# Differential attention: value products in 64-row halves of the keys, in three phases of bank pairs

**Profile.** The page is one execution under the profiler, slowest core; times in us unless marked ns, Lnnn a source line. Parts: engine busy times, 40 slices in busy tenths (PEclk is TensorE's granted clock), DMA queues, the critical chain, the costliest instruction groups (busy, mean ns, idle before and its releaser), DMA issues.

```text
span 3071.8 us, 58540 instructions; the slowest of 8 cores (3057.7 to 3071.8 us)
## 1 busy us (share of the span) xinstructions
PE 2860.0 (93%) x20944; PEld 1592.4 (52%) x20944; DVE 1326.2 (43%) x2381; ACT 1288.6 (42%) x1753; POOL 572.9 (19%) x946
## 2 busy tenths in 40 slices
PE   5899989889999999999978999898899999999998
PEld 3345545555444448448443554455554444584583
DVE  4755435554336221222776553454543352212237
ACT  4255567885223110221462555688842231102124
POOL 4600011121101110111365000112211021011113
PEclk9999999999999999999999999999999999999999
DMA  8332321121434775565455223202014357646632
GB/s 176 76 83 53 72 27 29 29 41 29 42 40 110 94 102 66 77 84 80 139 146 123 54 51 56 41 29 40 17 34 38 47 129 93 95 61 83 91 54 110
DMA packets 262457, 218.25 MB, mean 71 GB/s; under 512 B 65570, under 2 KB 235554, under 8 KB 262180
## 3 DMA queue, kind: packets, MB, share of 16 engines
q0 software_dynamic: 230240, 113.00, 29.8%
q1 hardware_dynamic: 31940, 101.52, 10.4%
HBM read 290.77 MB, written 33.55 MB: 106 GB/s over the span
## 4 chain that ended last, share of the span: by engine, by line
PE 81%; DVE 7%; ACT 4%; issue 4%; DMA 2%; POOL 1%; DVEq 0%; ACTq 0%; POOLq 0%; SPq 0%
PE ps L470 58%; PE ps L712 7%; PE ps L687 4%; PE ps L637 3%; ACT pt L953 2%; PE ps L535 2%; PE ps L659 2%; PE ps L592 1%; DMA wslot<-w_ukv_v 1%; PE ps L458 1%; PE ps L514 1%; ACT pt L951 1%; DVE odf L1239 1%; DVE onm L1225 1%; DVE onm L1241 1%
## 5 line engine op out<-in xcount | busy, mean ns | idle before, releaser
L470 PE MATMUL ps<-h2T,wslot 128*128 128x512 bf16 x2816 | 612.7, 379 | 0.0
L953 ACT ACTIVATE pt<-ps 128x1024 bf16<-128x1024 f32 (+1 forms) x576 | 528.9, 982 | 117.0 <-PE ps L687 115.6
L470 PEld LDWEIGHTS ps<-h2T,wslot 128*128 128x128 bf16 x2816 | 274.3, 98 | 325.2
L470 PE MATMUL ps<-hT,wslot 128*128 128x512 bf16 x1792 | 414.3, 380 | 4.1 <-DVE QT L1151 3.6
L951 ACT ACTIVATE pt<-ps 128x1024 bf16<-128x1024 f32 (+1 forms) x320 | 276.1, 896 | 227.4 <-PE ps L637 178.6
L995 ACT ACTIVATE sg<-ps 128x512 f32<-128x512 f32 x176 | 105.3, 598 | 634.6 <-PE ps L470 634.5
L712 PE MATMUL ps<-V,pt 128*128 128x129 bf16 x4352 | 330.1, 223 | 5.9 <-POOL pt L1544 4.9
L470 PE MATMUL ps<-wslot,hid 128*128 128x256 bf16 x2816 | 309.7, 273 | 0.0
L712 PEld LDWEIGHTS ps<-V,pt 128*128 128x128 bf16 x4352 | 252.6, 99 | 102.3 <-issue 95.7
L1307 DVE TENSOR_TENSOR hid<-ps,sg 128x512 bf16<-128x512 f32 x176 | 121.6, 691 | 419.4 <-PE ps L470 419.4
L470 PEld LDWEIGHTS ps<-wslot,hid 128*128 128x128 bf16 x2816 | 275.1, 98 | 32.5
(11 more groups left out here) (155 smaller groups left out, 3355.3 us busy)
## 6 DMA issues: line engine op xcount, KB each, us to landing
wslot<-w_ffn_gate POOLq DMA_DIRECT2D x44, 512.0 KB, 6.3
wslot<-w_ffn_up POOLq DMA_DIRECT2D x44, 512.0 KB, 8.1
wslot<-w_ffn_down POOLq DMA_DIRECT2D x16, 1408.0 KB, 12.2
xsA<-x SPq DMA_DIRECT2D x32, 512.0 KB, 8.8
xsD<-x SPq DMA_DIRECT2D x32, 512.0 KB, 3.6
y<-ys SPq DMA_DIRECT2D x32, 512.0 KB, 2.6
scr<-stg SPq DMA_DIRECT2D x24, 512.0 KB, 2.8
rtab<-rope_tabs SPq DMA_DIRECT2D x32, 256.0 KB, 4.0
```

Source lines behind the costliest of these rows:

```text
L470: ins = e.matmul(out, lhsT=lh, rhs=rh, start=i == 0, stop=i == n - 1)
L953: e.activation(out=p[:].rearrange("p (m q) -> p m q", m=2)[:, :, 0:w], in_=pair(r).rearrange("p (m q) -> p m q", m=2)[:, :, 0:w], func=AF.Exp,
```

**Old kernel.**

| | before |
|---|---|
| median of 3 runs | 3078.34 us (3072.16 to 3311.55) |
| the profiled execution | 3073.38 us |
| its span, slowest core | 3071.8 us (cores: 3057.7 to 3071.8) |
| granted TensorE clock, mean | 0.984 to 0.987 |
| PE busy | 2860.0 us, 93% |
| PEld (weight loads, beside PE) busy | 1592.4 us, 52% |
| ACT busy | 1288.6 us, 42% |
| value products L712 | 4352, 330.1 us busy, mean 223 ns |
| scores L687 | 1280 of 512 columns, 219.8 us busy, mean 355 ns |
| exponentials L953 | 576, 528.9 us busy, mean 982 ns |

**Computes.**

```python
a1 = masked_softmax(jnp.einsum('bhqd,bhkd->bhqk', qb1, k1).astype(jnp.float32) * scale, mask)
a2 = masked_softmax(jnp.einsum('bhqd,bhkd->bhqk', qb2, k2).astype(jnp.float32) * scale, mask)
w = (a1 - lam * a2).astype(v.dtype)
return jnp.einsum('bhqk,bhkd->bhqd', w, v)
```

**Change tried.** The 128 keys of a value product are split into rows 0 to 63 and 64 to 127. Each unit then takes two products of 64 rows, which must not write the same bank at the same time. The units are sorted by bank, and a step runs in three phases: in each, the upper half works on one bank and the lower half on another, alternately. Before the second and third phase TensorE waits for the last products of the phase before. Odd steps take the phases in the opposite order. In a round the first step's first phase is issued ahead of the scores, the other two behind them.

```diff
+        a_ph = sem("a_ph")
...
+                def halves(k, phases):
+                    h, qt, first, last, tiles = STD[k]
                     p = pt[k % 10]
+                    units = [[], [], []]
                     for kt, q0, col in tiles:
                         for m in range(2):
                             for qi in range(q0 // 128, 4):
-                                c0 = 512 * m + col + qi * 128 - q0
                                 n = 4 * m + qi
-                                ins = e.matmul(accd[:, n // 3, n % 3, :], lhsT=p[:, c0:c0 + 128],
-                                               rhs=Vd[h // 4][:, kt, h % 4, 0:129], start=kt == 0 and n % 3 == 0,
-                                               stop=True, skip_group_check=True)
-                    ins.then_inc(a_av, 1)
+                                units[n // 3].append((n, kt, 512 * m + col + qi * 128 - q0))
+                    order = ((0, 1), (2, 0), (1, 2)) if k % 2 == 0 else ((1, 2), (2, 0), (0, 1))
+                    for ph in phases:
+                        if ph:
+                            e.wait_ge(a_ph, 2 * (2 * (s * len(STD) + k) + ph))
+                        lists = [units[b] for b in order[ph]]
+                        for j in range(max(len(x) for x in lists)):
+                            for g in range(2):
+                                if j >= len(lists[g]):
+                                    continue
+                                n, kt, c0 = lists[g][j]
+                                rows = slice(64 * g, 64 * g + 64)
+                                fresh = kt == 0 and j == 0 and order[ph][g] not in [x for y in order[:ph] for x in y]
+                                ins = e.matmul(accd[:, n // 3, n % 3, :], lhsT=p[rows, c0:c0 + 128],
+                                               rhs=Vd[h // 4][rows, kt, h % 4, 0:129], start=fresh, stop=True,
+                                               skip_group_check=True)
+                                if ph < 2 and j == len(lists[g]) - 1:
+                                    ins.then_inc(a_ph, 1)
+                        if ph == 2:
+                            ins.then_inc(a_av, 1)
 
                 for begun, meets, _, small, _, _ in ORDD:
+                    for k in meets[:1]:
+                        meet(k)
+                        halves(k, (0,))
                     if begun is not None and begun >= 2:
                         score_d(s, begun)
                     for k in meets:
-                        meet(k)
+                        if k != meets[0]:
+                            meet(k)
+                            halves(k, (0,))
+                        halves(k, (1, 2))
```

**After the run.** Run time went up by 9.9%.

The changed kernel took 3378.66 us (median of 5 executions) beside 3073.84 us for the kernel before in the same session; the ratio is 1.0986, with a 95% interval of 1.0965 to 1.1008. It is 9.9% slower.

What follows compares the result with a forecast made beforehand. TensorE (52.2 of 60 us) and ScalarE (54.1) were both taken as nearly full. Switches -105, slots +30, third-phase waits +170 and second-phase waits +75 gave +170 us; idle time absorbs 55, leaving +115: 3190 us, range 3100 to 3270.

Steps and rivals of the forecast that it cites:

- a bare wait: Between phases of value products: TensorE waiting for its own last result, with nothing to hide it, costs about 0.30 us.
- a pair of half products: In the value products: upper and lower 64-row halves really run side by side, priced at 0.055 us a pair.
- switches between 64-row and 128-row operands: Between scores and value products: about 0.24 us per round goes in some 440 rounds, about -105 us.
- the wait ahead of the second phase: Within a step: mostly hidden by the scores, costing 0.05 to 0.1 us, except some 130 second meetings; +75 us in all.
- the waits ahead of the third phase: Within a step, before its last phase: bare in all 576 steps, +170 us.
- the bare ones ahead of the second: Second meetings of a round (groups of 16): the wait before the second phase is not hidden, some 130 times.
- nine slots of pairs: In each step's value products: phases hold 3, 3 and 3 pairs, nine slots for eight, 0.055 us x 576 steps, +30 us.
- TensorE's own sum: TensorE's work in the stage of the change: switches saved against uneven phases and waits added, +170 us.
- The step that failed: TensorE's clock in the stage of the change: the prediction as given has no term for it.
- The second failed step: In the stage of the change: TensorE's 13% idle time, waiting for ScalarE, should absorb about 55 us.
- the predicted 115: Whole kernel: the loss left of TensorE's +170 us after idle time absorbs about 55 us, +115 us.

**Why the prediction was wrong.**

The main cause of the result is the pair of waits in each of the 576 steps (a step is 128 keys against 512 queries of one head) by which TensorE waits for its own last products before it may go on in another bank, once ahead of the second and once ahead of the third of the step's three phases. With them taken away (upper rows always to one bank, lower rows always to the other two) and all else the same, the kernel took 3066.1 us; with them back, 3379.9 us; the kernel before takes 3074 us. The prediction named this cause and the direction, but said 3190 us, where 3378.7 us came, and its top was 3270. The loss, 307 us, lies wholly in the two stretches of the differential attention (the stages, from first to last value product, read on core 3); the figures below come from adding up the times from one matmul start to the next there.

**What a wait costs.** The prediction priced a bare wait (one with nothing to hide it) at 0.30 us, from a product's 0.22 us and 0.14 us to wake the engine. Measured: 0.365 us from the last start of a phase to the first of the next, of which 0.055 us would have gone by anyway, so 0.31 us, and the weight loads stand idle for 0.30 us. That held. The Trainium skill, on the page "TensorE: Matmul & The Clock Gate", section "Single matmul latency", puts a single product at (398 + N) / 2.4 ns. For N = 129 that makes an estimate of 220 ns; the trace agrees, with 217 to 220 ns for the 128-row products at full clock. The waits are there because, as "TensorEngine Tiling (Array Packing)" of the Trainium skill says under "Restrictions and Gotchas", row tiles may not use one PSUM bank at the same time and software must see to it; no run here let them.

**Do halves run side by side?** The prediction took a pair of half products, one on the upper and one on the lower 64 rows, at 0.055 us, by the scores of the diagonal. Measured 0.058 us. That held.

**How much TensorE gains from fewer switches.** The prediction took off 105 us for switches between 64-row and 128-row operands that go, and put back some 36 us where the wait ahead of the second phase stands behind the scores: -69 us. Measured -57 us. Going from products to scores fell from 0.182 to 0.036 us, but going from scores to products only from 0.301 to 0.291 us, as the wait for the first phase took the place of the switch. Without waits it was 0.16 us, so the switches themselves gave about 116 us and that wait took 0.13 us in each of 446 rounds, 58 us, where the prediction had put it at 0.05 to 0.1. With 128-row products the same wait cost nothing behind the scores (0.280 us with it, 0.284 without), as the switch was there anyway. On the switch itself, the Trainium skill says in "TensorEngine Tiling (Array Packing)", "Key Properties", that changing the tiling mode drains the engine. The traces show a price of about 0.1 us each way (scores to products 0.32 us with the switch and 0.22 without, products to scores 0.153 us where one product follows another in 0.058), and do not show whether it is a drain.

**The waits and uneven phases in sum.** The prediction had 170 us for the waits ahead of the third phase, 39 us for the bare ones ahead of the second, and 30 us for nine slots of pairs where eight products were: 239 us. Measured 253 us, of which 706 bare waits of 0.31 us (576 ahead of a third phase, 130 ahead of a second with no scores between) make 219 and leave 34 for the slots. So TensorE's own sum was +170 us in the prediction and about +196 us on the chip: the right mechanism, a little too small.

**The step that failed: what the waits do beside their own length.** The prediction had no term for the clock: it put a change of the clock at nothing, without a reason. In the stages of core 3 the engine ran 353 of 940 us at the lower of its two levels, 1.2 GHz instead of 2.4 GHz; before it was 27 of 633 us. What it did ahead of that, where the clock was still full, was to run in bursts of 5 to 12 half products with 0.3 us of idle weight loads between them. The stage's granted clock was 0.82 and 0.80 with both waits, 0.86 and 0.89 with one, and 0.97 without. The lower level cost 99 us, 89 more than before. The halves are not its reason: with 128-row products and the same waits the clock was 0.74 and 0.71, and the kernel took 3451.8 us. The Trainium skill's page "TensorE: Matmul & The Clock Gate" says under "What's actually happening" that a gate sets the array's clock by how busy the engine has lately been. The order of the half-product runs fits that: the same 8704 half products were spread over 628 us without waits, 815 us with one and 940 us with both. The share of the time that the profile counts as busy does not tell these runs apart (84%, 81% and 83% in the first stretch), and which trait of the bursts brings the clock down stays open.

**The second failed step: idle time that should absorb 55 us.** The prediction took 13% of idle time, from one stretch of 60 us, for waiting for ScalarE. In both stages of the kernel before TensorE was idle for 70 us (11%), and its scores waited 39.5 us for ScalarE: there was not enough of it to absorb 55 us. The wait for ScalarE did shrink, by 34 us at the scores. But 51 us of new time came up between the scores and the first phase of a block (the steps that share the same accumulators). The profile shows 31.4 us of it as TensorE idle until VectorE is done with the accumulators; most of the rest is the last scores' own run. The first phase wants the accumulators ahead of the round's scores, and in rounds that take up no value products TensorE probably runs straight on, as ScalarE is hardly ever behind (8.3 us). Part of that is the order's doing: 128-row products in the new order, with no waits, took 3091.4 us beside 3074.4 us before, and waited 20.4 us for VectorE where the kernel before waited 0.4 us. With a few us of other gaps, this part of the sum grew by 22 us where the prediction took off 55.

The gap between the predicted 115 and the measured 307 us is thus 26 us of TensorE's own sum, 77 us of idle time that was not given back, and 89 us of clock. With the clock priced right the prediction would still have been about 100 us short; neither of the two failed steps makes up the gap alone.

**What to carry to other kernels.**

An engine that waits for its own last result pays the whole way through, here 0.31 us of idle time against 0.055 us of work per product. In a loop of about one microsecond that was 0.33 us per step for one wait, and it is dear twice over where the clock follows. Side-by-side half products are only worth having if their banks can be split once and for all, or if other work can be put into each wait; neither was run as a complete kernel. Splitting the banks takes accumulators of their own for the upper and lower halves and an addition at the end, which the run without waits leaves out. Where two engines limit a loop in turn, taking 0.24 us per round from one of them gives little: with the switches gone and no waits the kernel gained 0.3%, and 0.8% over 128-row products in the same order.

**What the runs showed of the hardware that was not expected.**

- The share of busy time does not tell the clock. In the stage, the matmul records cover 83% of the first stretch with both waits (386 of 467 us) and 84% without waits (263 of 315 us), at a granted clock of 0.82 and 0.97; with 128-row products and waits it was 85% (418 of 494 us) at 0.74.
- At the lower clock half and whole products slow down about alike. With both waits, half products go from 0.029 us from start to start to 0.049 and 128-row products from 0.058 to 0.091 us; without waits, from 0.028 to 0.053 us, and in the kernel before from 0.058 to 0.105 us. The waits lose least, 0.365 to 0.469 us. In all, a microsecond at the lower level cost 0.28 to 0.30 us with both waits (99 us in 353, 164 us in about 547).
- Weight loads of 64 rows are hardly shorter than those of 128 rows (mean 96 ns without waits, 99 ns in the kernel before), yet 8704 of them beside 8704 half products kept the pace of one pair in 0.058 us.
